# Turning the expert tiles on TensorE instead of VectorE in a two-layer trunk kernel

### Which function is being tuned?

```python
def moe_swiglu(h, w_router, b_router, w_gu, w_down):
    logits = (h @ w_router).astype(jnp.float32) + b_router.astype(jnp.float32)
    top_logit, top_idx = lax.top_k(logits, TOP_K)
    top_w = jax.nn.softmax(top_logit, axis=-1)
    gates = jnp.sum(jax.nn.one_hot(top_idx, N_EXPERTS, dtype=jnp.float32) * top_w[..., None], axis=-2)
    out = jnp.zeros_like(h)
    for e in range(N_EXPERTS):
        out = out + gates[..., e:e + 1] * swiglu(h, w_gu[e], w_down[e])
    return out

def swiglu(h, w_gu, w_down):
    gate, up = jnp.split(h @ w_gu, 2, axis=-1)
    return (jax.nn.silu(gate) * up) @ w_down
```

### What was edited?

The hidden tile and the fetched token rows are turned by TensorE. `unit_turn` moves from VectorE to TensorE: 12 matmuls with 32 columns of `hh` as the stationary operand and the identity as the moving one, into PSUM bank 2; ScalarE copies the result to `he` (`unit_hT`). It stands behind a down product, for the hidden tile that the next down product takes. `turn_xg` also moves to TensorE: 8 full-width transposes into banks 6 and 7, behind the first down product of an item. `xg` reads PSUM. The waits for the turned rows become waits for `gat_done`, and `unit_hidden` no longer waits for the turn before.

```diff
@@ pool
-            def fetch_rows(i, first=False):
+            def fetch_rows(i):
                 pool.wait_ge(src_ready, i + 1)
-                if first:
-                    pool.wait_ge(gat_done, 4)
-                else:
-                    pool.wait_ge(rows_turned, i)
+                pool.wait_ge(gat_done, i * 2 + 4)
...
@@ tensor
+            def turn_xg(n):
+
+                pe.wait_ge(x_rows, n * 16)
+                for k in range(KT):
+                    m = pe.transpose(PS[:, 6 + k // HK, (k % HK) * P:(k % HK) * P + CAP], xg_rows[0:CAP, k * P:(k + 1) * P],
+                                     ident[0:CAP, 0:CAP])
+                    if k % HK == HK - 1:
+                        m.then_inc(gat_done, 1)
...
+            def unit_turn(n):
+                pe.wait_ge(h_ready, n)
+                for b in range(3):
+                    for a in range(0, P, 32):
+                        m = pe.matmul(PS[a:a + 32, 2, b * P:(b + 1) * P], hh[:, b * P + a:b * P + a + 32], ident[:, :],
+                                      start=True, stop=True, skip_group_check=True)
+                m.then_inc(hT_psum, 1)
...
                 if first:
                     pe.wait_ge(silu_done, FB + 1)
                     unit_gu(G_MOE + 4, 0, (0,))
+                    unit_turn(FB + 1)
                 else:
-                    pe.wait_ge(h_ready, i * EU + (FB + 1))
                     unit_gu(G_MOE + 4, i * EU, (0,))
...
                 unit_down(G_MOE + 8, i * EU + (FB + 1), i * EU, True)
+                unit_turn(i * EU + (FB + 2))
+                if not last:
+                    turn_xg(i + 1)
 
                 with pe.Fori(1, EU - 1 if last else EU) as u:
                     pe.wait_ge(go_act, i * EU + u)
                     pe.wait_ge(go_dve, i * EU + u)
-                    pe.wait_ge(h_ready, i * EU + u + (FB + 1))
                     unit_gu(G_MOE + 4, i * EU + u)
                     unit_down(G_MOE + 8, i * EU + u + (FB + 1), i * EU + u)
+                    unit_turn(i * EU + u + (FB + 2))
@@ scalar
-                act.wait_ge(rows_turned, n)
+                act.wait_ge(gat_done, n * 2 + 1)
                 for k in range(HK):
-                    m = act.activation(xe[:, k, :], xg_turned[:, k, :], ACT.Copy,
+                    m = act.activation(xe[:, k, :], PS[:, 6, k * P:k * P + CAP], ACT.Copy,
...
+            def unit_hT(n):
+                act.wait_ge(hT_psum, n)
+                act.activation(he[:, :], PS[:, 2, 0:MAIN], ACT.Copy).then_inc(hT_ready, 1)
...
                 output(G_MOE + 4, i * EU)
+                unit_hT(i * EU + (FB + 1))
...
                         act.sem_inc(go_act, 1)
+                    unit_hT(i * EU + u + (FB + 2))
@@ vector
-            def turn_xg(n):
-
-                dve.wait_ge(x_rows, n * 16)
-                for to in range(0, P, 32):
-                    for of in range(0, CAP, 32):
-                        m = dve.transpose(xg_turned[to:to + 32, :, of:of + 32],
-                                          xg_rows[of:of + 32, :].rearrange("p (k c) -> p k c", c=P)[:, :, to:to + 32])
-                m.then_inc(rows_turned, 1)
-
...
                 dve.wait_ge(silu_done, n)
-                dve.wait_ge(hT_ready, n - 1)
                 dve.tensor_tensor(hh[:, 0:MAIN], sg[:, 0:MAIN], PS[:, 1, 0:MAIN], ALU.mult).then_inc(h_ready, 1)
-
-            def unit_turn(n, finished=None):
...
             unit_hidden(FB + 1)
             next_rows(0)
-            unit_turn(FB + 1)
             tables()
...
```

More of the change, by code:

```diff
@@ L190, in trunk @@
         xe = gain[:, 0:KT * CAP].rearrange("p (k c) -> p k c", c=CAP)
-        xg_turned = xn[:, 0, 0:KT * CAP].rearrange("p (k c) -> p k c", c=CAP)
         ye = raw[:, 0, 0:D]
@@ L239, in trunk @@
         x_stored, src_ready, x_rows, rows_held = sem("x_stored"), sem("src_ready"), sem("x_rows"), sem("rows_held")
-        rows_turned = sem("rows_turned")
         rows_zero, rows_psum, dst_ready, y_evac, rows_written, y_loaded, y_seen = (
@@ L505, in fetch_rows @@
                                         bass.IndirectOffsetOnAxis(ap=origin[0:CAP, :], axis=0)).then_inc(x_rows, 16)
-            fetch_rows(0, True)
+            fetch_rows(0)
             write_rows(0)
@@ L515, in _ @@
             pool.wait_ge(rows_written, last_item * 16 + 16)
-            pool.wait_ge(rows_turned, last_item)
+            pool.wait_ge(gat_done, last_item * 2 + 4)
             pool.sem_inc(y_seen, 1)
@@ L1021, in item @@
                     turn_rows()
-                if first:
-                    pe.wait_ge(h_ready, FB + 1)
                 unit_gu(G_MOE + 4, i * EU, (1,))
@@ L1416, in unit @@
                     if end:
-                        xg(i + 1)
+                        xg(i + 2)
                     else:
                         act.sem_inc(go_act, 1)
+                    unit_hT(i * EU + u + (FB + 2))
                 with act.Fori(0, EU - 2) as u:
@@ L1969, in compare @@
                 m.then_inc(sel_ready, 1)
-            def turn_xg(n):
-                dve.wait_ge(x_rows, n * 16)
-                for to in range(0, P, 32):
-                    for of in range(0, CAP, 32):
-                        m = dve.transpose(xg_turned[to:to + 32, :, of:of + 32],
-                                          xg_rows[of:of + 32, :].rearrange("p (k c) -> p k c", c=P)[:, :, to:to + 32])
-                m.then_inc(rows_turned, 1)
             def xg(n):
-                dve.wait_ge(rows_turned, n)
-                for k in range(HK, KT):
-                    m = dve.tensor_scalar(xe[:, k, :], xg_turned[:, k, :], vcol[:, V_N12 + k:V_N12 + k + 1], None,
+                dve.wait_ge(gat_done, n * 2 + 2)
+                for j in range(HK):
+                    k = HK + j
+                    m = dve.tensor_scalar(xe[:, k, :], PS[:, 7, j * P:j * P + CAP], vcol[:, V_N12 + k:V_N12 + k + 1], None,
                                           ALU.mult)
@@ L2106, in unit @@
                         dve.tensor_copy(dst[0:CAP, :], held[0:CAP, :]).then_inc(dst_ready, 1)
-                    unit_turn(i * EU + u + (FB + 2), (i * EU + u) * (2 * RING) + 2 * (G_MOE + 10))
                 if last:
@@ L2114, in item @@
                     add_rows()
-                else:
-                    turn_xg(i + 1)
                 unit(EU - 2, None if last else True)
@@ L2120, in item @@
                     dve.sem_inc(go_dve, 1)
-            def last_turn(i):
-                unit_turn(i * EU + (FB + 1), (i * EU - 1) * (2 * RING) + 2 * (G_MOE + 10))
             dve.wait_ge(used, 2 * (G_MOE + 4))
@@ L2135, in _ @@
                 next_rows(i)
-                last_turn(i)
                 item(i, False)
-            last_turn(last_item)
             item(last_item, True)
```

### What does the profiler show before the change?

How to read it: one execution, slowest core, us unless ns; L and a number is a source line. 1 busy time by engine, 2 the same in 40 slices (tenths; PEclk the granted TensorE clock), 3 DMA queues, 4 the chain that set the end, 5 groups by cost and what they waited for, 6 DMA issues and landing times.

```text
span 1395.2 us, 45695 instructions
## 1 busy us (share of the span) xinstructions
PE 1375.8 (99%) x19352; PEld 1285.7 (92%) x19355; DVE 675.4 (48%) x1677; ACT 311.9 (22%) x514; POOL 38.5 (3%) x60
## 2 busy tenths in 40 slices
PE   8999999999999999999999999999999999999978
PEld 6888888888888999999999999999999999999966
DVE  7886555467985533323522433433532433332365
ACT  7565444456443200100100000000000000010022
POOL 1010000000000000000000000000000000000000
PEclk9999999999999999999999999999999999999989
DMA  8577555556432999999999999999999999999980
GB/s 317 180 242 251 189 187 182 181 180 228 153 119 74 357 393 409 404 402 410 409 398 410 410 398 410 410 396 410 410 399 410 410 399 410 410 408 409 409 315 32
DMA packets 124313, 450.90 MB, mean 323 GB/s; under 512 B 14000, under 2 KB 14000, under 8 KB 124256
## 3 DMA queue, kind: packets, MB, share of 16 engines
q1 hardware_dynamic: 119952, 435.21, 81.1%
q0 software_dynamic: 4160, 14.85, 3.1%
q10 hardware_dynamic: 144, 0.03, 0.0%
HBM read 442.71 MB, written 7.34 MB: 323 GB/s over the span
## 4 chain that ended last, share of the span: by engine, by line
PE 97%; DVE 1%; DMA 1%; issue 0%; ACT 0%; POOL 0%; DVEq 0%; POOLq 0%; ACTq 0%
PE PS L959 60%; PE PS L530 10%; PE PS L532 10%; PE PS L531 10%; PE PS L957 2%; DMA raw<-in_ple_w_proj 1%; PE PS L581 1%; PE PS L825 0%; DVE w_lo L2011 0%; PE PS L671 0%; PE PS L599 0%; DVE he L2002 0%; PE PS L935 0%; PE PS L1056 0%; PE PS L915 0%
## 5 line engine op out<-in xcount | busy, mean ns | idle before, releaser
L2002 DVE STREAM_TRANSPOSE he<-junk 32x96 f32<-32x96 f32 x896 | 241.7, 270 | 216.6 <-PE PS L959 205.5
L959 PE MATMUL PS<-raw,gain 128*32 128x384 f32 x2712 | 328.3, 491 | 0.0
L959 PE MATMUL PS<-SC,gain 128*32 128x384 f32 x2664 | 323.0, 491 | 0.0
L957 PE MATMUL PS<-raw,gain 128*32 128x128 f32 x2712 | 305.6, 273 | 0.0
L957 PE MATMUL PS<-SC,gain 128*32 128x128 f32 x2664 | 299.8, 273 | 0.0
L957 PEld LDWEIGHTS PS<-raw,gain 128*32 128x32 f32 x2712 | 295.3, 110 | 0.2
L957 PEld LDWEIGHTS PS<-SC,gain 128*32 128x32 f32 x2664 | 290.8, 110 | 0.4 <-issue 0.4
L530 PE MATMUL PS<-w_hi,xT_hi 128*128 128x512 f32 x536 | 214.1, 399 | 8.2 <-DVE w_lo L2011 6.9
L532 PE MATMUL PS<-w_lo,xT_hi 128*128 128x512 f32 x536 | 210.0, 392 | 0.0
L531 PE MATMUL PS<-w_hi,xT_lo 128*128 128x512 f32 x536 | 209.7, 391 | 0.0
L1378 ACT ACTIVATE junk<-PS 128x384 f32<-128x384 f32 x56 | 27.4, 490 | 776.7 <-PE PS L959 776.7
(11 more groups left out here) (296 smaller groups left out, 1213.0 us busy)
## 6 DMA issues: line engine op xcount, KB each, us to landing
raw<-in_e_w_gu SPq DMA_DIRECT2D x226, 512.0 KB, 9.1
SC<-in_e_w_gu SPq DMA_DIRECT2D x222, 512.0 KB, 9.1
SC<-in_e_w_down SPq DMA_DIRECT2D x114, 512.0 KB, 9.2
raw<-in_e_w_down SPq DMA_DIRECT2D x110, 512.0 KB, 9.1
raw<-in_ffn_w_gu SPq DMA_DIRECT2D x44, 512.0 KB, 4.6
raw<-in_w_in_c SPq DMA_DIRECT2D x32, 512.0 KB, 5.2
raw<-in_ffn_w_down SPq DMA_DIRECT2D x22, 512.0 KB, 4.9
raw<-in_w_in_ab SPq DMA_DIRECT2D x20, 512.0 KB, 6.4
```

What stands on the lines that cost most here:

```text
L957: pe.matmul(PS[CAP:P, bank, k * P:(k + 1) * P], tokens[k], w[:, MAIN:N], start=start and k == 0, stop=stop, skip_group_check=True)
L959: m = pe.matmul(PS[32 * k:32 * (k + 1), bank, 0:MAIN], tokens[k], w[:, 0:MAIN], start=start, stop=stop, skip_group_check=True)
L2002: m = dve.transpose(he[to:to + 32, :].rearrange("p (b c) -> p b c", c=P)[:, :, of:of + 32], hh[of:of + 32, 0:MAIN].rearrange("p (b c) -> p ...
```

### How long did it take before?

| | |
|---|---|
| median of 3 runs | 1397.38 us |
| the profiled execution | 1397.06 us |
| its span | 1395.2 us |
| busy: TensorE, its weight loads | 1375.8, 1285.7 us |
| busy: VectorE, ScalarE, POOL | 675.4, 311.9, 38.5 us |
| granted TensorE clock, mean | 0.996 of full speed |
| DMA in the expert stage | about 410 GB/s |

### Did it help?

Slower: a run takes 2.8% more time than it did.

The changed kernel takes 1437.26 us (median of 4 runs, 1435.96 to 1438.20), the one before 1397.51 in the same series (1397.06 to 1399.41): a ratio of 1.0282 [1.0267, 1.0297]. The forecast was 1437. By the profiled executions the span went from 1395.2 to 1434.2 us, 39.0 more.

What follows compares the result with a forecast made beforehand. TensorE was taken to bound the expert stage, with no holes. 37.4 + 9.0 + 1.1 - 8.0 = 39.5 us on 1397.06 gave 1436.6, forecast 1437 us (1430 to 1445, chance 0.74; wider range 1426 to 1457).

Steps and rivals of the forecast that it cites:

- 55 hidden turns: Expert stage, TensorE: 12 matmuls turn each hidden tile, 0.68 us each, 37.4 us in all (27 to 72).
- 7 row turns: Experts 1 to 7, TensorE: 8 transposes 0.88 us plus format change 0.40, 1.28 each, 9.0 us in all.
- first item's rows: First expert: the fetched rows land late, at 489.5, and TensorE waits 1.1 us (0 to 4).
- tail: End of the kernel: projection weights land in 8.9 us instead of 13.5, the first scatter comes sooner, 8 us back.
- rival (a): Hidden turns: pairs of passes hold up the strips, 1.31 us a turn, total 1471 us; chance 0.07.
- The sign that it named: Expert stage in the new profile: 115 to 116 us between two row fetches.
- rival (c): Row turns: the fetched rows come late in every expert, about 3 us x 6, total 1455 us; chance 0.05.
- (e): Whole change: it does not do what it says, the waits staying where they were; no size or chance given.
- Rival (b): Tail: landings stay slow at the end, so it gives back 2.2 us, total 1442 us; chance 0.09.
- (d): Expert stage: the weights' DMA paces the units, TensorE's added work disappears into its waits, total 1390 us; chance 0.03.

Runs made afterwards that it cites:

- experiment 1: The changed kernel with only the hidden tile turned on TensorE, the fetched rows turned by VectorE as before: 1427.48 us, 1.0200 of the kernel before.
- Experiment 2: The changed kernel with only the fetched rows turned on TensorE, the hidden tiles turned by VectorE as before: 1416.22 us, 1.0123 of the kernel before.
- experiment 4: The kernel before with 12 unused matmuls of the turn's shape added on TensorE behind each down product, VectorE's turns kept: 1429.48 us, ratio 1.0220.
- experiment 3: The kernel before with VectorE's hidden turns left out except the first (result not the right one): 1394.48 us, ratio 0.9967.
- 6: The changed kernel with each hidden tile turned by 3 full-width transposes instead of 12 strip matmuls: 1440.85 us, 1.0298 of the kernel before.
- experiment 5: The changed kernel with each hidden tile turned twice, 24 matmuls instead of 12: 1481.01 us, 1.0588 of the kernel before.

### Why was the prediction right, and where its terms were off?

In us; the sum of what was measured is 39.3, against 39.0 by the spans.

| term | predicted | measured |
|---|---|---|
| 55 hidden turns | 37.4 (0.68 each) | 38.8 (0.706) |
| 7 row turns | 9.0 (1.28 each) | 7.6 (1.09) |
| first item's rows | 1.1 | 0.3 |
| gaps in loading weights | none | 1.8 |
| tail | -8.0 | -9.25 |

**The turn.** Its mechanism held: strips side by side, 0.109 us for each of six instructions, and a little at the ends. The doubled turn excludes rival (a), and the item of experiment 1 gives nearly the same, 0.704. The sign that it named, 115 to 116 us between two row fetches, left out the rows' turn; by its own terms they are 116.4 apart (7 x 16.44 and 1.28), and 116.61 was measured.

**The row turn** was mis-sized by its model. L581 has 128 moving columns, these transposes 96: 8 x 0.08 = 0.66 instead of 0.88. The change of format was taken as 0.40 from one row and is 0.43.

**The first item.** The fetch went out at 481.63, 481.5 predicted, and landed in 7.2 us, the shortest of the seven; TensorE waited 0.3 us for it instead of 1.1. Experiment 2 shows how near it was to a large price: 7.7 us and a lowered clock, as soon as the tables stand behind VectorE's turn. Later items never waited; the fetches landed in 7.2 to 9.6 us, so rival (c) is out. So is (e): 24 L989 stand behind each down product, and VectorE's 16 transposes are gone.

**The tail.** This is the step that failed in size, 9.25 us against 8.0. The prediction started from the 14.0 us that the halves took behind the two reads of `ybuf` in the kernel before, and let them fall by 5.1 us in 71, to 8.9. The fall was sized roughly right, the start was not. Issues of the changed kernel between 1305 and 1320 us, behind those reads, and between 1365 and 1377:

```profile
raw<-in_e_w_gu SPq DMA_DIRECT2D x4, 512.0 KB, 10.8
...
SC<-in_e_w_down SPq DMA_DIRECT2D x6, 512.0 KB, 6.7
```

So the halves stood at 10.8 where it had been 14.0, and fell by some 4.1 us from there. TensorE's wait before the projection was 0 where 1.6 was forecast. The third gate tile, the last that VectorE splits ahead of the output copies, landed in 7.85 us instead of 8.9 and set the end, as the chain shows. That slower demand is the cause is shown by experiment 4, which has the same 10.8 behind the reads; experiment 3 bounds VectorE's share. It is not the level of the undisturbed ring ahead of the reads that counts. That level fell as well, from 8.8 to 5.5 (issues from 1200 to 1250), but in experiment 2, with the units of before, it is 6.1, and behind the reads the halves take 13.0 us all the same, and 13.0 again at the projection. Rival (b) is out, and so is (d): the weights' transfers paced nothing, since the unit grew by the whole turn.

**What was not foreseen.** Once in each of the seven items that have the tiny matmuls, some 4 us after them (7.5 in the first item), TensorE's weight loads stop. The timeline of the weight loads, beside the first two rows of the changed kernel's TensorE timeline above:

```profile
598.42 0.11 PEld L961 LDWEIGHTS PS<-raw,gain 128*32 128x32 f32 x1 [0.27 <-issue]
```

Two L961 start 0.38 us apart (598.04 and 598.42) instead of 0.11. In the five items behind it the excess is 0.16 to 0.26 us, and near 484 us it is 0.39: 1.8 us in all. The profile shows no semaphore behind it. It is found in all seven items of the changed kernel and in no item of experiments 1, 2 and 4 to 6, whose lengths add up without it (experiment 5: 7 x 17.27 + 1.09 + 0.24 = 122.22 for 122.12 measured). The cause is open. The misses have both signs (turns +1.4, gaps +1.8, row turns -1.4, first item -0.8, tail -1.25) and cancel to 0.25, so the total came closer than its terms; that is luck.

### What carries over to other kernels?

Relieving an engine gives back only what the bound engine waits for: here 276 us of VectorE's work gave about 2.4 us, and 12 small matmuls per tile cost 0.7 us each time on the engine that had no room. Look for the holes of the bound engine and move work only into them; the last turn in the hole of the tail, with the down product and the copies in a better order, made the kernel 0.5% faster. Before moving work out of a wait, see how long a wait remains, because the clock can fall behind it and eat the gain. And before reading a difference of one or two microseconds between two traces, see whether the clock fell in one of them and not in the other.

### What did the runs show of the hardware?

- Landing times follow demand steeply. Halves of 512 KB landed in 8.8 us at an item of 110.31 us (42 MB each), in 6.1 at 111.47 (experiment 2, which also had one pause of 7.7 us near 490, so that part of its fall may be owed to that), and in 5.5 at 116.61 (all at 1200 to 1250 us). Behind two further reads of 1 MB they took 14.0, 13.0 and 10.8; at the projection 13.5, 13.0 and at most 6.8. So in these runs what brought a disturbed ring back was the slower unit (16.43 us instead of 15.72), not the level ahead of the disturbance.
- Matmuls on different 32-column strips start out of program order, by up to 0.3 us (872.61 against 872.89 for the last of the turn).
- A wait of TensorE of 2.0 to 2.3 us can leave the clock as it is or lower it: it stayed behind 2.00 (changed kernel) and 2.23 us (before), and fell to 0.50 for 3 us or more behind 2.13 (experiment 4), 2.23 (experiment 2) and 2.31 (experiment 1). The length of the wait alone does not tell which; what does is open. Behind the longer waits of these traces from the stage of the experts on (2.89, 3.77, 6.37, 6.69, 6.86 and 7.72 us) it fell or was down already when the wait ended; behind the shorter ones there (up to 1.51 us) it stayed. Fifteen matmuls of zeros, which left a wait of 1.10, prevented it.
- The change between strips and full width costs 0.43 to 0.5 us, more than three full-width transposes themselves.
